# A decoder block on 8 cores: order of index keys, keys and queries, a split row norm, and wider down-projection blocks

### Which function is being tuned?

```python
h = _rmsnorm(x, norm1_g)
q, k, v, q_i, k_i, w_i, u_b, v_b, g_a, g_b = _split_cols(h @ w_in)
q = _rmsnorm(q per head, q_norm_g); k = _rmsnorm(k per head, k_norm_g)   # 8 heads x 128
k_i = _rmsnorm(k_i, idx_k_norm_g)                                        # 16 index heads x 64, one index key
# per block of 128 queries:
head_scores = relu(einsum('bqhd,bsd->bqhs', q_i, k_i))
score = where(causal, einsum('bqhs,bqh->bqs', head_scores, w_i), -inf)
sel = top_k(score, 256)
logits = q . k[sel] * scale + rel_bias[bucket(distance)]
out_a = softmax(logits) @ v[sel]
out_b = gelu(u_b) * (w_spatial @ rmsnorm(gelu(v_b)) + b_spatial)         # chunks of 128
merged = sigmoid(g_a) * (out_a @ w_proj_a) + sigmoid(g_b) * (out_b @ w_proj_b)
x = x + merged @ w_out
h = _rmsnorm(x, norm2_g)
x = x + (silu(h @ w_ffn_gate) * (h @ w_ffn_up)) @ w_ffn_down
```

### What was edited?

Index keys are made ahead of the keys, and the bias-table pieces move to the later key units, with their re-reading through DRAM split in two. The index queries of the later half are the last work of stage 0; the queries of the later half move into the attention's fill, at its front, and are completed before the first attention tile (number 7) begins. In both norms, the statistics (`xnorm`, ScalarE) and the scaling (`xscale`, VectorE) become separate steps, placed apart; the second norm has three row buffers in place of two. Stage 0's value units and transposes stand in a new order, in which S is `xnorm`, T `xscale`, X `xtr`, and "t,b" the value unit of row tile t and weight block b. The down projection's weight blocks are 512 columns wide with at most 8 rows of tiles, in place of 256 with at most 16.

```diff
     bl['v'] = [o.block('w_in', 8 + b, 256) for b in range(4)]
+    bl['ki'] = o.block('w_ki', 0, 80)
     bl['k'] = [o.block('w_in', 4 + b, 256) for b in range(4)]
-    bl['ki'] = o.block('w_ki', 0, 80)
+    bl['qi1'] = [o.block('w_in', 12 + b, 256) for b in range(4)]
     bl['q1'] = [o.block('w_in', b, 256) for b in range(4)]
-    bl['qi1'] = [o.block('w_in', 12 + b, 256) for b in range(4)]
...
     def xstep(i):
         o.add('xnorm', i)
+
+    def xscale(i):
+        o.add('xscale', i)
         if i + 3 < 16:
             xload(i + 3)
...
-    order = [(0, 0), (1, 0), (2, 0), (3, 0), (0, 1), (1, 1), (2, 1), (3, 1), (4, 0), (4, 1), (5, 0), (5, 1),
-             (0, 2), (1, 2), (2, 2), (3, 2), (4, 2), (5, 2), (6, 0), (6, 1), (6, 2), (7, 0), (7, 1), (7, 2)]
-    order += [(t, b) for t in range(8, 16) for b in range(3)]
-    before = {0: 1, 1: 2, 2: 3, 6: 4, 8: 5, 14: 6, 18: 7, 21: 8}
-    before.update({3 * t: t + 1 for t in range(8, 15)})
...
+    begin = 'X1 0,0 1,0 S2 0,1 1,1 T2 X2 S3 2,0 2,1 T3 0,2 X3 S4 1,2 2,2 3,0 T4 3,1 X4 S5 3,2 4,0 T5 S6 4,1'
+    for t in range(5, 16):
+        begin += ' X%d %d,2 %d,0 T%d S%d %d,1' % (t, t - 1, t, t + 1, t + 2, t)
+    begin += ' 15,2'
...
-    parts = [(q, h, p) for h in range(8) for q in range(2) for p in range(2)]
-    for b in range(4):
-        for cc in range(2):
-            for i, hx in enumerate(CHUNK_OF):
-                fm(d, 'k', (b, cc, hx), bl['k'][b])
-                d.add(0.2, lambda a=parts[(2 * b + cc) * 4 + i]: table_part(*a))
-    d.add(0, lambda: o.add('skew'))
-    for hx in CHUNK_OF:
-        fm(d, 'ki', (hx,), bl['ki'], after=ki_done)
-    for b in range(4):
-        for cc in range(2):
-            fm(d, 'q', (b, cc, 1), bl['q1'][b])
...
+    for hx in CHUNK_OF:
+        fm(d, 'ki', (hx,), bl['ki'])
...
+    parts = [(q, h, p) for q in range(2) for h in range(8) for p in range(2)]
+    for b in range(4):
+        for cc in range(2):
+            for i, hx in enumerate(CHUNK_OF):
+                fm(d, 'k', (b, cc, hx), bl['k'][b], after=k_done)
+                n = (2 * b + cc) * 4 + i
+                if n == 1:
+                    d.add(0, lambda: (o.add('kdup'), o.add('wsplit')))
...
+                if n >= 12:
+                    for a in parts[(n - 12) * 8 // 5:(n - 11) * 8 // 5]:
+                        d.add(0.2, lambda a=a: table_part(*a))
+                if n == 24:
+                    d.add(0, lambda: o.add('skew', 0))
+    d.add(0, lambda: (o.add('skew', 1), o.add('smat', 7, 0), o.add('smat', 6, 0)))
     for b in range(4):
         for cc in range(2):
             fm(d, 'qi', (b, cc, 1), bl['qi1'][b])
...
         if k > 0 and k not in self.near_t:
             return
+        if k == 7:
+            self.fill_upto('q1')
...
     o.norm_banks = [2]
     for b in range(4):
         for cc in range(2):
+            fm(d, 'q', (b, cc, 1), bl['q1'][b])
+    d.mark('q1')
+    for b in range(4):
+        for cc in range(2):
             fm(d, 'qi', (b, cc, 0), bl['qi0'][b])
...
             tm(d, 'o', (b, tt), ob[b], 256)
+            if b == 6 and tt >= 1:
+                d.add(0, lambda tt=tt: o.add('xscale', 16 + tt - 1))
             if b == 6 and tt >= 2:
                 d.add(0.5, lambda tt=tt: t2(tt - 2))
         d.add(0, lambda tt=tt: n2(tt))
+    d.add(0, lambda: o.add('xscale', 23))
...
-        for dblk in range(8):
-            for f0, nf in ((0, 16), (16, 6)):
-                blk = o.block('w_down', dblk, 256, row0=(fp * 22 + f0) * 128, K=nf)
+        for dblk in range(4):
+            for f0, nf in ((0, 8), (8, 8), (16, 6)):
+                blk = o.block('w_down', dblk, 512, row0=(fp * 22 + f0) * 128, K=nf)
...
-        xn2 = [R(179.5 + 4 * i, 4 * KB) for i in range(2)]
+        xn2 = [R(179.5 + 4 * i, 4 * KB) for i in range(3)]
...
-                        ins = e.matmul(psb[tt][:, 0:256], aT[:, f0 + c, tt * 128:(tt + 1) * 128], slot[:, c, 0:256],
+                        ins = e.matmul(psb[tt], aT[:, f0 + c, tt * 128:(tt + 1) * 128], slot[:, c, :],
                                        start=(f0 + c == 0), stop=(f0 + c == 21))
...
-                    q.wait_ge(H['xtr'], 2 * (m - 1))
+                    q.wait_ge(H['xtr'], 2 * (m - 1) if m < 16 else max(32, 2 * (m - 2)))
```

More of the change, by code:

```diff
@@ L282, in plan_stage0 @@
     xstep(0)
+    xscale(0)
     xstep(1)
+    xscale(1)
     xtr(0)
     tiles = [(CHUNK_OF[t // 4], t % 4) for t in range(16)]
-    order = [(0, 0), (1, 0), (2, 0), (3, 0), (0, 1), (1, 1), (2, 1), (3, 1), (4, 0), (4, 1), (5, 0), (5, 1),
-             (0, 2), (1, 2), (2, 2), (3, 2), (4, 2), (5, 2), (6, 0), (6, 1), (6, 2), (7, 0), (7, 1), (7, 2)]
-    order += [(t, b) for t in range(8, 16) for b in range(3)]
-    before = {0: 1, 1: 2, 2: 3, 6: 4, 8: 5, 14: 6, 18: 7, 21: 8}
-    before.update({3 * t: t + 1 for t in range(8, 15)})
[L292 to L301, removed]
+    begin = 'X1 0,0 1,0 S2 0,1 1,1 T2 X2 S3 2,0 2,1 T3 0,2 X3 S4 1,2 2,2 3,0 T4 3,1 X4 S5 3,2 4,0 T5 S6 4,1'
+    for t in range(5, 16):
+        begin += ' X%d %d,2 %d,0 T%d S%d %d,1' % (t, t - 1, t, t + 1, t + 2, t)
+    begin += ' 15,2'
+    for what in begin.split():
+        if what[0] in 'STX':
+            step, t = {'S': xstep, 'T': xscale, 'X': xtr}[what[0]], int(what[1:])
+            if t < 16:
+                d.add(0.5 if what[0] == 'X' else 0, lambda step=step, t=t: step(t))
+            if what == 'T14':
+                d.add(0, lambda: o.add('table_loads'))
+        else:
+            t, b = (int(i) for i in what.split(','))
+            tm(d, 'v', (b,) + tiles[t], bl['v'][b], 256)
     for t, (hx, i) in enumerate(tiles):
@@ L310, in table_part @@
         o.opens(bank, 'e1')
-    parts = [(q, h, p) for h in range(8) for q in range(2) for p in range(2)]
-    for b in range(4):
-        for cc in range(2):
-            for i, hx in enumerate(CHUNK_OF):
-                fm(d, 'k', (b, cc, hx), bl['k'][b])
-                d.add(0.2, lambda a=parts[(2 * b + cc) * 4 + i]: table_part(*a))
-    d.add(0, lambda: o.add('skew'))
-    def ki_done(u):
-        o.at['ki_mm'] = u.n + 1
-    for hx in CHUNK_OF:
-        fm(d, 'ki', (hx,), bl['ki'], after=ki_done)
-    for b in range(4):
-        for cc in range(2):
-            fm(d, 'q', (b, cc, 1), bl['q1'][b])
[L325 to L328, removed]
     def spread(n, a):
@@ L333, in spread, with k_done @@
         o.opens(bank, 'wmask')
-    d.add(0, lambda: o.add('kdup'))
+    for hx in CHUNK_OF:
+        fm(d, 'ki', (hx,), bl['ki'])
+    def k_done(u):
+        o.at['k_mm'] = u.n + 1
+    parts = [(q, h, p) for q in range(2) for h in range(8) for p in range(2)]
[6 more added lines that the diff above has]
+                    d.add(0, lambda: (o.add('kdup'), o.add('wsplit')))
+                if n in (4, 6, 8, 10):
+                    d.add(0.9, lambda n=n: spread((n - 4) // 4, n // 2 % 2))
+                if n == 12:
+                    d.add(0, lambda: o.add('signs'))
+                if n >= 12:
[4 more added lines that the diff above has]
+    d.add(0, lambda: (o.add('skew', 1), o.add('smat', 7, 0), o.add('smat', 6, 0)))
     for b in range(4):
@@ L337, in plan_stage0 @@
             fm(d, 'qi', (b, cc, 1), bl['qi1'][b])
-            if (b, cc) == (0, 0):
-                d.add(0, lambda: (o.add('signs'), o.add('smat', 7, 0), o.add('smat', 6, 0)))
     return d
@@ L809, in down @@
         o.todo[blk] += 1
-        d.add(nf * 0.5, piece)
+        d.add(nf * 1.0, piece)
     for fp in range(2):
@@ L898, in build @@
     w_up = din("w_up", [22, 128, 16 * 256])
-    w_down = din("w_down", [8, 128, 44 * 256])
+    w_down = din("w_down", [4, 128, 44 * 512])
     c_bf = din("c_bf", [128, 592])
@@ L956, in build @@
         RING = [r.rearrange("p (c n) -> p c n", c=16) for r in RINGF]
+        WIDE = [r.rearrange("p (c n) -> p c n", c=8) for r in RINGF]
         KI_SLOT = [r[:, 0:16 * 80].rearrange("p (c n) -> p c n", c=16) for r in RINGF]
@@ L963, in build @@
         qiT = [R(111.5 + 8 * i, 8 * KB, BF16, "p (x c) -> p x c", c=128) for i in range(2)]
[L964 to L967, removed]
+        wT = R(95.5, 4 * KB, F32)
+        w_parts = [R(99.5 + 2 * i, 2 * KB) for i in range(3)]
+        wtmp = R(105.5, 2 * KB, F32, "p (x q) -> p x q", q=16)
+        wl = R(107.5, 512, F32, "p (x a) -> p x a", a=2)
         hX = [R(127.5 + 16 * i, 16 * KB, BF16, "p (c t) -> p c t", c=16) for i in range(4)]
@@ L1020, in x_rows @@
         def x_rows(m):
-            return (XB[m % 3], XN[m % 2]) if m < 16 else (x1[m - 16], xn2[m % 2])
+            return (XB[m % 3], XN[m % 2]) if m < 16 else (x1[m - 16], xn2[m % 3])
         def hT_place(m):
@@ L1124, in tensor_engine @@
                     q.wait_ge(H['u'], 44 * (fp + 1))
-                    slot = RING[o.slot_of[u.blk]]
+                    slot = WIDE[o.slot_of[u.blk]]
                     for c in range(nf):
-                        ins = e.matmul(psb[tt][:, 0:256], aT[:, f0 + c, tt * 128:(tt + 1) * 128], slot[:, c, 0:256],
```

(34 more changed lines are left out.)

### Where does the old version spend its time?

How to read it: one execution, slowest core, us unless ns; L and a number is a source line. 1 busy time by engine, 2 the same in 40 slices (tenths; PEclk the granted TensorE clock), 3 DMA queues, 4 the chain that set the end, 5 groups by cost and what they waited for, 6 DMA issues and landing times.

```text
span 2151.7 us, 34675 instructions; the slowest of 8 cores (2140.1 to 2151.7 us)
## 1 busy us (share of the span) xinstructions
PE 2047.8 (95%) x13360; PEld 1210.2 (56%) x13510; DVE 725.1 (34%) x1396; ACT 599.8 (28%) x1053; POOL 143.1 (7%) x273
## 2 busy tenths in 40 slices
PE   3999999999999889999999899999999999999999
PEld 2885444334444444854478644444688644444888
DVE  2431123778888862026632511110111111101111
ACT  3444553778776632230000500000000000000000
POOL 0000001000000000000000000000000000000000
PEclk8999999999999999999999999999999999999999
DMA  8452139552343355835995244444334544443554
GB/s 218 141 113 45 32 69 167 110 96 67 84 94 94 94 127 138 203 61 116 249 232 119 53 73 73 73 76 79 69 69 76 94 73 75 77 79 66 113 121 114
DMA packets 80528, 221.72 MB, mean 103 GB/s; under 512 B 15408, under 2 KB 18096, under 8 KB 78064
## 3 DMA queue, kind: packets, MB, share of 16 engines
q0 software_dynamic: 38736, 137.34, 37.1%
q1 hardware_dynamic: 41632, 82.16, 11.6%
HBM read 328.20 MB, written 29.88 MB: 166 GB/s over the span
## 4 chain that ended last, share of the span: by engine, by line
PE 75%; DVE 11%; issue 4%; DMA 4%; ACT 4%; DVEq 0%; POOL 0%; ACTq 0%; SPq 0%; POOLq 0%
PE ps L1116 57%; PE ps L1127 14%; DVE arena L1506 5%; ACT arena L1266 2%; DMA arena<-w_in 2%; DVE arena L1402 1%; DVE arena L1542 1%; PE ps L1175 1%; DVE arena L1509 1%; DMA arena<-escr 1%; ACT arena L1306 1%; DMA arena<-w_out 1%; PE ps L1148 1%; DVE arena L1546 1%; DVE arena L1508 1%
## 5 line engine op out<-in xcount | busy, mean ns | idle before, releaser
L1116 PE MATMUL ps<-arena 128*128 128x512 bf16 (+2 forms) x8106 | 1557.5, 348 | 14.2 <-DMA arena<-w_out 2.1
L1116 PEld LDWEIGHTS ps<-arena 128*128 128x128 bf16 (+1 forms) x8256 | 800.4, 99 | 683.2 <-issue 35.0
L1127 PE MATMUL ps<-arena 128*128 128x256 bf16 x2816 | 307.7, 273 | 2.0 <-DVE arena L1626 2.0
L1127 PEld LDWEIGHTS ps<-arena 128*128 128x128 bf16 x2816 | 275.4, 98 | 34.8 <-issue 3.0
L1379 ACT ACTIVATE arena<-ps 128x512 f32<-128x512 f32 x88 | 52.5, 597 | 690.7 <-PE ps L1116 690.7
L1626 DVE TENSOR_TENSOR arena<-ps,arena 128x512 bf16<-128x512 f32 x88 | 60.8, 691 | 540.5 <-PE ps L1116 540.5
L1506 DVE TENSOR_SCALAR_CACHE_REDUCE arena<-arena 128x2048 bf16<-128x2048 f32 (+6 forms) x112 | 172.6, 1541 | 5.4 <-DVE arena L1509 0.3
L1306 ACT ACTIVATE arena<-ps,arena 128x512 bf16<-128x512 f32 (+1 forms) x266 | 156.6, 658 | 37.4 <-PE ps L1175 36.3
L1633 DVE TENSOR_TENSOR arena<-arena,ps 128x256 f32<-128x256 f32 x128 | 53.9, 421 | 255.2 <-PE ps L1127 255.2
L1266 ACT ACTIVATE arena<-arena 128x2048 bf16<-128x2048 f32 x24 | 45.7, 1906 | 240.0 <-DVE arena L1620 221.9
L1326 ACT ACTIVATE arena<-ps,arena 128x512 bf16<-128x512 f32 (+1 forms) x160 | 95.0, 657 | 41.3 <-PE ps L1206 41.1
(11 more groups left out here) (105 smaller groups left out, 835.8 us busy)
## 6 DMA issues: line engine op xcount, KB each, us to landing
arena<-w_in POOLq DMA_DIRECT2D x96, 512.0 KB, 8.9
arena<-w_gate POOLq DMA_DIRECT2D x44, 512.0 KB, 6.8
arena<-w_up POOLq DMA_DIRECT2D x44, 512.0 KB, 6.2
arena<-x_perm SPq DMA_DIRECT2D x16, 1024.0 KB, 7.2
gscr<-arena SPq DMA_DIRECT2D x64, 256.0 KB, 3.6
arena<-gscr SPq DMA_DIRECT2D x64, 256.0 KB, 7.4
arena<-w_down POOLq DMA_DIRECT2D x32, 512.0 KB, 7.0
arena<-x_perm SPq DMA_DIRECT2D x32, 256.0 KB, 15.6
```

The source lines that it names most:

```text
L1116: ins = e.matmul(out, lhs(c), rhs(c), start=(c == 0), stop=(c == u.mms - 1))
L1127: ins = e.matmul(psb[tt][:, 0:256], aT[:, f0 + c, tt * 128:(tt + 1) * 128], slot[:, c, 0:256], start=(f0 + c == 0), stop=(f0 + c == 21))
```

### How long did it take before?

| | before |
|---|---|
| time, median of 3 runs (range) | 2156.89 us (2154.19 to 2158.86) |
| the profiled execution's own time | 2153.31 us |
| its span on the slowest core (2) | 2151.7 us |
| spans of the 8 cores | 2140.1 to 2151.7 us |
| TensorE busy | 2047.8 us, 95% |
| VectorE busy | 725.1 us, 34% |
| ScalarE busy | 599.8 us, 28% |
| mean granted TensorE clock, by core | 0.991 to 0.995 |

### Faster or slower?

Change in run time: -1.2%.

The kernel after takes 0.9876 of the time of before (95% interval 0.9855 to 0.9896): about 27 us less than 2157.9 us, so about 2131 us.

The account below looks back on a forecast made before the run. TensorE is busy 95% of the span, so moved work pays only where it idles. Second norm 8, first rows 3 and down 2 us, with 0 for the attention, sum to 13 us off 2156.9: 2144 us, range 2128 to 2158.

Parts of the forecast that it names:

- the size of that start: First rows of stage 0: units laid between transposes fill some of the roughly 39 us of waits, mostly loading; 3 us, an estimate.
- The second norm: Second norm: scaling one unit later, with a third buffer, takes VectorE's wait for ScalarE's statistics off; 8 us back.
- Down: Down projection: 1408 pairs of 256-column matmuls become 512-column ones, saving about 1 to 3 us; 2 us taken.
- The queries: Attention: 27.6 us of queries moved in come out as 27.6 us more gate units; 0, with 5 us either way.
- The way to a slower kernel: Late second weight block before the third row, query weights colliding with bias-table copies: over 20 us lost, 2165 us; slower 0.12.

### Why was the prediction right in sign and half as large as the gain?

**The main cause: stage 0's row norm.** The kernel became about 27 us faster (ratio 0.9876, interval 0.9855 to 0.9896). Two thirds of it come from the beginning, where row tiles are normed and transposed while values are made: with the new order and the split norm alone, and all else as before, the kernel took 0.9915 of the time (0.9891 to 0.9939), and the mean span over the cores fell by 14.1 of the 22.3 us in the profiled executions (by 15.4 of 24.6 us between the medians of all executions kept). It has two halves. In the later rows the statistics are made one row ahead; that is 7.3 of the 15.6 us by which the values end earlier, shown by putting the statistics back into the same row and nothing else: a row then took 6.81 us in place of 6.14, the values ended 7.3 us later, and the median span was 6.6 us longer. The other 8.3 us, by subtraction, lie in the first rows, where TensorE now has four value units to do while the third row loads, where it had one: from 24 to 48 us it idles 6.4 us in place of 12.8 on core 2. Its granted clock is higher there too (0.86 against 0.77); what share of the 8.3 us the clock has was not parted.

**The step that failed: the size of that start.** The prediction counted 3 us there, and 15.6 came. It took the whole span's wait of transposes for the scaling (49.4 us), set off the second norm, and called most of the remaining 39 us loading, "which stays". On core 2 the first 180 us hold 42.3 us of that wait, not 39, and the change brought them to 28.8. The loading did stay: in both kernels the DMA engines are full from 24 to 42 us. But waiting for a load is time that other work can have, and the change laid three value units into it; the 6 us of idle TensorE at 30 to 36 us showed the room. And the steady rows were not in the sum at all. Behind 66 us a transpose waits only about 0.6 us for its scaling, 5.0 us in total, so it looks nearly done; the row's period (6.92 us, from one transpose to the next) against TensorE's own work in a row (6.14 us, as it later turned out) is what counts: 0.78 us in each of the last eight rows.

**The second norm: 8 us counted, 3 to 4 us measured** (3.9 by the mean of the cores, 2.9 on the median core). The wait was read rightly, its removal was not. The scaling was laid one output unit later, but a row's last output unit and the next row's first are evacuated right behind each other, so only 0.4 us of VectorE's work moved in front of it. VectorE still waits 2.52 us for ScalarE in every row, where it waited 2.91, and the row went from 6.52 to 6.14 us. That "the scaling is moved behind the next unit" is not yet that it stops waiting: from the start of the statistics to the scaling are 2.7 us. With the scaling yet another unit later that wait is gone, and the row still takes 5.85 us, because the transposes go on waiting for the scaling (1.30 us, where it was 1.55 in the whole change).

**Down: 2 us counted, 4.2 us measured.** The matmuls fell from 307.7 us (2816 of 256 columns) to 304.2 us (1408 of 512), 3.5 us, and the rest came off the tail: on core 3, from the last matmul's end to the end of the span are 4.4 us before and 3.5 us after. The prediction divided a window by the matmuls seen in it, and a window also counts those cut by its edges (498 in 54 us, where 109.3 ns each make 494); the busy time of the whole group has no edges. The Trainium skill, "TensorE: Matmul & The Clock Gate", section "Back-to-back issue gap", gives for a matmul by itself, at full clock, the time of its columns and a fixed 2.5 ns. By that, an estimate, 1408 matmuls fewer are 3.5 us, and the trace agrees.

**The queries: 0 counted, with 5 us either way, and about 3.5 us found.** The reasoning held in the main: the attention leaves gate units over, so 27.6 us of units put into it push as many out behind it. With the queries back in stage 0 the index scores start 31.7 us later, and the last gate unit ends 2.0 us later; the kernel took 0.9898 of the time (0.9824 to 0.9972), and its mean span was 2125.1 to 2126.6 us in three executions, against 2121.1 to 2123.6 us in four of the whole change. The new order of index keys, keys and bias table was not run by itself; with the queries it brought the first output unit only 0.8 us beyond the start alone (1078.7 to 1077.9 us).

**The way to a slower kernel** that the prediction feared, a late second weight block in front of the third row, did not come: those units ran at 25 to 33 us, ahead of the row's data, and the third row's transposes started at 38.7 us against 39.5 before. The query weights hardly collided: at the attention's start on core 3 TensorE waited once for such a block, 3.1 us.

In sum, 13 us were forecast and about 27 us came (22.3 by the profiled mean spans): up to the end of the values the start gave 12.6 us more than counted, down 2.2 more, the second norm 4.1 less, and 1.5 us were lost between the values and the first output unit. The time, about 2131 us, lies inside the range of 2128 to 2158 us, near its lower end: the range was wide enough for a largest term that was five times too small.

### What carries over to other kernels?

For a loop across engines, measure the period from one turn to the next, and follow the ring that makes it, the chain of steps that comes back to its own start; the wait that the profile names on the busy engine (0.6 us here) is only what is left of it. A step that waits for another engine's result has to move back by more than that engine's latency, counted in the waiting engine's own work, before the wait goes (0.4 us of work against 2.7 us of statistics did little; a whole row did all); then look which ring is next. And idle time under a load isn't fixed because the load is: ask what else could run there, and whether moved work finds idle time at its new place or only pushes other work out.

### What did the runs show of the hardware?

- TensorE's clock fell behind the gap in the first rows. In the kernel before TensorE did nothing from 30 to 36 us, and the granted clock was 0.50 (the 1.2 of the two levels 1.2 and 2.4 GHz) from 36 to 42 us; the 16 transposes there took 1.86 us, against 1.05 us at a clock of 1.00 later. So the gap cost more than its length. In the kernel after, where TensorE idled 5.4 us ahead of the same transposes, they took 1.86 us too, at 0.61 from 36 to 42 us. The very first 16 transposes also took 1.86 us, although the column says 1.00 for that stretch.
- TensorE's busy time hides part of a ring's cost: a row's 48 matmuls count as 5.40 us up to the last one's end, while in an unbroken stream the next work starts 5.24 us after the first of them (48 at 109.3 ns are 5.25). Ahead of a wait that difference counts as busy. Between 66 and 138 us the kernel before shows 4.4 us of idle TensorE, while eight rows of 0.78 us are 6.2. The Trainium skill, "Trainium Kernel Development and Optimization", section "Best Practices", says not to judge the distance to roofline by matmul busy time; this trace agrees.
- Of the stages above, eight cores with one program differ most in the attention: from the first index score to the last masked product the kernel after took 454.2 us on core 0 and 467.4 us on core 3, in one execution. A difference of 2 or 3 us between two single cores is therefore no finding. The mean over the eight cores is a steadier ruler: 2121.1 to 2123.6 us in four executions of that kernel.
